# Encoder step: slot 0's probabilities turned ahead of the narrow projection, forget rows one slot later, sink rows built earlier on VectorE

**Profile.** One profiled execution on the slowest core, in us unless ns is written; L12 is line 12 of the kernel. 1 busy time (PEld: TensorE's weight loads), 2 busy tenths in 40 slices (PEclk: granted clock), 3 DMA queues, 4 the chain that ended last, 5 costly groups with the idle time before them and its releaser, 6 DMA issues.

```text
span 1074.2 us, 20385 instructions
## 1 busy us (share of the span) xinstructions
PE 1058.4 (99%) x7347; PEld 1043.9 (97%) x7347; DVE 676.3 (63%) x1260; ACT 538.6 (50%) x920; POOL 223.4 (21%) x361
## 2 busy tenths in 40 slices
PE   8899999999999999999999999999999999999998
PEld 8789899999999999999999999999999999999998
DVE  6877548777777763333987665667777777433364
ACT  5356455555555543333757544545555555433353
POOL 5600132222223320001310102222223333100000
PEclk9999999999999999999999999999999999999999
DMA  9623243555545555454454444265555555455442
GB/s 242 175 69 99 88 137 88 161 170 156 151 144 154 144 150 158 145 151 142 135 157 127 109 119 133 84 139 168 163 160 152 143 150 156 144 153 150 144 118 69
DMA packets 281926, 150.39 MB, mean 140 GB/s; under 512 B 5592, under 2 KB 278816, under 8 KB 281872
## 3 DMA queue, kind: packets, MB, share of 16 engines
q1 hardware_dynamic: 279184, 144.20, 47.5%
q0 software_dynamic: 2544, 5.40, 1.8%
q10 hardware_dynamic: 144, 0.05, 0.0%
HBM read 145.54 MB, written 4.08 MB: 139 GB/s over the span
## 4 chain that ended last, share of the span: by engine, by line
PE 94%; DVE 3%; ACT 1%; issue 1%; DMA 1%; POOL 0%; SPq 0%; DVEq 0%; POOLq 0%; ACTq 0%
PE bank L668 27%; PE bank L670 27%; PE bank L669 27%; PE bank L695 3%; PE bank L698 2%; PE bank L708 1%; PE bank L1039 1%; DMA raw<-in_w_att_in 1%; DVE wl L1480 1%; PE bank L941 1%; PE bank L902 1%; PE bank L724 0%; PE bank L1124 0%; PE bank L1126 0%; PE bank L1125 0%
## 5 line engine op out<-in xcount | busy, mean ns | idle before, releaser
L1480 DVE TENSOR_TENSOR wl<-raw,wh 128x1024 fp32r<-128x1024 f32 x270 | 332.3, 1231 | 250.4 <-ACT wh L1181 248.5
L668 PE MATMUL bank<-hH,wh 128*128 128x320 f32 x1280 | 399.7, 312 | 1.7 <-DVE mix L1528 1.5
L669 PE MATMUL bank<-hL,wh 128*128 128x320 f32 x1280 | 395.6, 309 | 0.0
L670 PE MATMUL bank<-hH,wl 128*128 128x320 f32 x1280 | 395.5, 309 | 0.0
L1181 ACT ACTIVATE wh<-raw 128x1024 fp32r<-128x1024 f32 x270 | 284.4, 1055 | 180.0 <-PE bank L670 166.6
L668 PEld LDWEIGHTS bank<-hH,wh 128*128 128x128 f32 x1280 | 240.5, 188 | 2.9 <-DVE mix L1528 1.7
L669 PEld LDWEIGHTS bank<-hL,wh 128*128 128x128 f32 x1280 | 240.5, 188 | 0.2
L670 PEld LDWEIGHTS bank<-hH,wl 128*128 128x128 f32 x1280 | 240.4, 188 | 0.0
L668 PE MATMUL bank<-hidden_hi,wh 128*128 128x320 f32 x720 | 223.5, 310 | 0.5 <-ACT mix L1369 0.5
L669 PE MATMUL bank<-hidden_lo,wh 128*128 128x320 f32 x720 | 222.5, 309 | 0.0
L670 PE MATMUL bank<-hidden_hi,wl 128*128 128x320 f32 x720 | 222.5, 309 | 0.0
(11 more groups left out here) (375 smaller groups left out, 1034.4 us busy)
## 6 DMA issues: line engine op xcount, KB each, us to landing
raw<-in_w_ffn_up SPq DMA_DIRECT2D x128, 512.0 KB, 4.1
raw<-in_w_ffn_down SPq DMA_DIRECT2D x64, 512.0 KB, 3.9
raw<-in_w_rec_in SPq DMA_DIRECT2D x24, 512.0 KB, 3.9
raw<-in_w_att_in SPq DMA_DIRECT2D x18, 512.0 KB, 4.8
raw<-in_w_ple_gate SPq DMA_DIRECT2D x16, 512.0 KB, 4.1
raw<-in_w_att_out SPq DMA_DIRECT2D x8, 512.0 KB, 3.7
raw<-in_w_rec_out SPq DMA_DIRECT2D x8, 512.0 KB, 4.1
raw<-in_w_ple SPq DMA_DIRECT2D x4, 512.0 KB, 3.5
```

The lines of the kernel that those rows point to most:

```text
L668: mmul(out, a, rh[:, k, :], start=first, stop=False)
L669: mmul(out, a, rl[:, k, :], start=False, stop=False)
L670: m = mmul(out, b, rh[:, k, :], start=False, stop=last)
L1480: V.tensor_tensor(wl[:, u % R, :], raw[:, u % R, :], wh[:, u % R, :].bitcast(F32), ALU.subtract).then_inc(lo_ready, 1)
```

**Starting point.**

| | before |
|---|---|
| median of 3 executions | 1079.49 us |
| fastest execution | 1077.99 us |
| profiled execution, time | 1075.87 us |
| profiled execution, span | 1074.2 us |
| PE busy (matmul) | 1058.4 us, 99% |
| DVE busy | 676.3 us, 63% |
| ACT busy | 538.6 us, 50% |
| POOL busy | 223.4 us, 21% |

**Computes.**

```python
def att_mixer(h, w_in, fox_fb, swa_sink, w_out, fox_cache, swa_cache):
    qa, ka, va, fa, qb, kb, vb = split_cols(h @ w_in, ATT_SIZES)
    ...
    logf = jax.nn.log_sigmoid(fa + fox_fb)       # 8 columns of w_in: the narrow projection
    ...
    oa = fox_prompt(qa, ka, va, logf)            # scores get cumsum(logf) of the query minus that of the key
    ob = swa_prompt(qb, kb, vb, sink)            # window of 3 chunks
    ...
    out = jnp.concatenate([oa.reshape(b, S, FOX_HEADS * HEAD_DIM), ob], axis=-1) @ w_out

def sink_attend(q, k, v, sink, valid):
    s = jnp.einsum('bnqhgd,bnkhd->bnhgqk', q, k) * (HEAD_DIM ** -0.5)
    m = jnp.maximum(jnp.max(s, axis=-1, keepdims=True), sk)          # sk: the head's sink
    e = jnp.exp(s - m)
    w = e / (jnp.sum(e, axis=-1, keepdims=True) + jnp.exp(sk - m))
    return jnp.einsum('bnhgqk,bnkhd->bnqhgd', w, v)
```

**Patch.** In the list of events slot 0's "PT" follows unit 6 directly, ahead of the two turns of the cache; "narrow" goes from behind unit 6 to behind slot 0's "PV", past unit 7; "lf" goes from in front of unit 9 to behind slot 1's values ("vt", 1). With the new order the banks are dealt anew. The steps that hang on these move along: the exponential and logarithm of the forget values run in slot 1's "PT" and not slot 0's, their difference behind slot 2's scores, and the split of the embedding (`peL`) behind slot 1's scores, with a wait for it on ScalarE ahead of the copy that overwrites its source. The seven small operations that lay out the sinks leave `cache_in` and run in two parts around the statistics of the first norm, where they also wait for the sinks' load.

```diff
--- before.py
+++ after.py
@@ -60,9 +60,9 @@
 def attention_events():
 
     e = [("cache", 4), ("u", 4), ("pe", 0), ("pe", 1), ("par", 0), ("u", 5),
-         ("S", 0), ("pe", 2), ("pe", 3), ("vt", 0), ("norm", 0), ("u", 6), ("narrow", 0), ("cache", 0), ("cache", 1),
-         ("PT", 0), ("S", 1), ("par", 2), ("par", 3), ("u", 7), ("norm", 1), ("PV", 0), ("cache", 2), ("cache", 3), ("o", 0), ("u", 8),
-         ("PT", 1), ("S", 2), ("lf", 0), ("u", 9), ("norm", 2), ("PV", 1), ("vt", 1), ("o", 1), ("u", 10)]
+         ("S", 0), ("pe", 2), ("pe", 3), ("vt", 0), ("norm", 0), ("u", 6), ("PT", 0), ("cache", 0), ("cache", 1),
+         ("S", 1), ("par", 2), ("par", 3), ("u", 7), ("norm", 1), ("PV", 0), ("narrow", 0), ("cache", 2), ("cache", 3), ("o", 0), ("u", 8),
+         ("PT", 1), ("S", 2), ("u", 9), ("norm", 2), ("PV", 1), ("vt", 1), ("lf", 0), ("o", 1), ("u", 10)]
     for s in range(2, 6):
         e += [("PT", s), ("S", s + 1)]
         e += [("u", 2 * s + 7), ("norm", s + 1)] if s < 5 else [("norm", s + 1), ("u", 2 * s + 7)]
@@ -1257,7 +1257,7 @@
                             A(peH[:].rearrange("p a t -> p (a t)"), pef[:].rearrange("p a t -> p (a t)"), ACT.Copy).then_inc(sem("pe_hi"), 1)
                     elif name == "PT":
                         pt_copy(i)
-                        if i == 0:
+                        if i == 1:
                             act.wait_ge(sem("lf_abs"), 1)
                             A(lfz[1], lfz[1], ACT.Exp, scale=-1.0).then_inc(sem("lf_exp"), 1)
                             act.wait_ge(sem("lf_exp"), 1)
@@ -1267,6 +1267,8 @@
                             A(FrowR[0:8, :], Frow, ACT.Copy)
                             A(FrowR[64:72, :], Frow, ACT.Copy).then_inc(sem("Frow_hi"), 1)
                     elif name == "vt":
+                        if i == 1:
+                            act.wait_ge(sem("pe_split"), 1)
                         tok_copy(name, i)
                     elif name == "narrow":
                         gi = gid("narrow0", 0)
@@ -1566,7 +1568,7 @@
                     bank_full(dve, gid("pt_s", s - 2))
                 if s == 0:
                     dve.wait_ge(sem("const2"), 1)
-                    dve.wait_ge(sem("sinks"), 2)
+                    dve.wait_ge(sem("sinks"), 3)
                 masks = [MFox[:, 2 * P:], MFox[:, P:]] * 2 + [MS[:]] if fox else [MSwa[:, P:], MSwa[:]] * 2 + [MFox[:, 0:P + TS]]
                 for i, (bk, c0, c, w) in enumerate(pieces(s)):
                     if i % 2 == 0:
@@ -1612,6 +1614,16 @@
                     bank_full(dve, gid("par", i))
                     n = (P, 96 + 8 * (i // 2))[i % 2]
                     V.tensor_copy((PC, NC)[i % 2][:, i // 2, 0:n], gbank(gid("par", i))[:, 0:n]).then_inc(sem("par_in"), 1)
+
+                def sink_rows(half):
+                    src = sinkb[:].rearrange("p (a b) -> p a b", b=2)[:, :, half:half + 1]
+                    rows = slice(64 * half, 64 * half + 64)
+                    V.tensor_copy(sink5[:, :, 2 * half:2 * half + 1], src)
+                    V.tensor_copy(sink5[:, :, 2 * half + 1:2 * half + 2], src)
+                    V.tensor_copy(sink5[rows, :, 4:5], src[rows]).then_inc(sem("sinks"), 1)
+                    if half:
+                        dve.wait_ge(sem("sinks"), 2)
+                        V.tensor_scalar(nsink5[:].rearrange("p a b -> p (a b)"), sink5[:].rearrange("p a b -> p (a b)"), -1.0, None, ALU.mult).then_inc(sem("sinks"), 1)
 
                 def x_in(j):
                     gi = gid("x", j)
@@ -1638,8 +1650,11 @@
                 dve.wait_ge(sem("narrow_hi"), 1)
                 V.tensor_tensor(wide0[:, :, 32:40], wnr[:, 0], wide0[:, :, 0:8].bitcast(F32), ALU.subtract)
                 V.tensor_tensor(wnL[:], wnr[:, 1], wnH[:].bitcast(F32), ALU.subtract).then_inc(sem("narrow_split"), 1)
+                dve.wait_ge(sem("ld_band"), 16 * 3)
+                sink_rows(0)
                 mean_square("mixpre0")
                 lo(4)
+                sink_rows(1)
                 rms_diagonal("mixpre0")
                 lo(5)
                 rms_rows("mixpre0")
@@ -1662,13 +1677,14 @@
                     elif name == "cache":
                         cache_in(i)
                     elif name == "narrow":
-                        dve.wait_ge(sem("pe_hi"), 1)
-                        V.tensor_tensor(peL[:].rearrange("p a t -> p (a t)"), pef[:].rearrange("p a t -> p (a t)"),
-                                        peH[:].rearrange("p a t -> p (a t)").bitcast(F32), ALU.subtract).then_inc(sem("pe_split"), 1)
                         narrow_rows(lfz)
                     elif name == "S":
                         scores_moved(i)
                         if i == 1:
+                            dve.wait_ge(sem("pe_hi"), 1)
+                            V.tensor_tensor(peL[:].rearrange("p a t -> p (a t)"), pef[:].rearrange("p a t -> p (a t)"),
+                                            peH[:].rearrange("p a t -> p (a t)").bitcast(F32), ALU.subtract).then_inc(sem("pe_split"), 1)
+                        elif i == 2:
                             dve.wait_ge(sem("lf_ln"), 1)
                             dve.wait_ge(sem("narrow_step0"), 4)
                             V.tensor_tensor(lfz[0], lfz[2], lfz[1], ALU.subtract).then_inc(sem("lf_ready"), 1)
@@ -1697,15 +1713,6 @@
                     for grp in range(2):
                         ins = V.tensor_copy(kcdup[64 * half:64 * half + 64, grp, :], gbank(gi)[64 * grp:64 * grp + 64, 0:P])
                 ins.then_inc(sem("cache_read"), 1)
-                for half in range(2):
-                    src = sinkb[:].rearrange("p (a b) -> p a b", b=2)[:, :, half:half + 1]
-                    rows = slice(64 * half, 64 * half + 64)
-                    V.tensor_copy(sink5[:, :, 2 * half:2 * half + 1], src)
-                    V.tensor_copy(sink5[:, :, 2 * half + 1:2 * half + 2], src)
-                    ins = V.tensor_copy(sink5[rows, :, 4:5], src[rows])
-                ins.then_inc(sem("sinks"), 1)
-                dve.wait_ge(sem("sinks"), 1)
-                V.tensor_scalar(nsink5[:].rearrange("p a b -> p (a b)"), sink5[:].rearrange("p a b -> p (a b)"), -1.0, None, ALU.mult).then_inc(sem("sinks"), 1)
 
             def sum_forget():
 
```

**Forecast.** TensorE was taken to set the time, with matmul 99% of the span. Gaps worth 1.5 and 4.9 us made 6.4 us, less 2.8 us given back: 3.6 us, for a forecast of 1075.5 us, range 1072 to 1079.

**Effect.** The kernel needs nearly the same time, 0.35% less.

The kernel after takes 1073.67 us (median of 7 executions, 1072.14 to 1074.51), the kernel before 1077.74 us: 4.07 us less, a ratio of 0.9965 with a 95% interval of 0.9956 to 0.9974. One of the seven executions of the kernel before took 1149.67 us and is left out of the ratio.

The account below looks back on a forecast made before the run.

Parts of the forecast that it names:

- The gap in front of unit 5: Unit 5 starts 1.53 us late behind the sink rows on VectorE; moving them to the norm's sums returns nearly 1.5 us.
- The second gap with the clock behind it: At slot 0's turns, bank waits of 1.77 and 1.46 us and some 1.7 us of clock loss go: about 4.9 us.
- What would be given back: New waits in slots 0 and 2 under the new order: about 0.5, 0.8 and 1.5 us, together 2.8 us.
- the second cache turn behind ScalarE's copy: In the new order this turn follows ScalarE's copy of a turn just made, costing about 0.8 us.
- The wait for slot 0's division: Slot 0's probabilities are wanted right behind unit 6 while VectorE is still dividing them: about 0.5 us.
- The wait for the forget rows' bank: Slot 2's last turn reuses that bank, which VectorE sums only behind slot 2's division: some 1.5 us up to the second scan.
- The waits around slot 0: Slot 0's turns lose bank waits of 1.77 and 1.46 us; new waits of about 0.5 and 0.8 us come back.
- the sum of 3.6 us: Over the eight slots, 6.4 us gained from both gaps less 2.8 us given back leaves 3.6 us.
- Behind the slots the work is the same: After the eight slots the kernel's work was said to be unchanged; no gain or loss was counted there.
- The strongest way to the other side: Logarithm, slot 2's exponentials, division and scans chain late; slots 2 and 3 wait 5 us or more, clock dips: about 1081 us.

**Why the prediction was right, and where its sizes were off.**

The main cause of the 4.07 us: TensorE stood still three times for 4.76 us in all (1.53, 1.77 and 1.46 us) while the first slots were worked off, for banks that VectorE copied out late, and ran the next matmuls at a lower clock. The new order and the earlier sink rows took that away and brought back shorter waits, listed with 1.71 us. Between two fixed points of TensorE's program the kernel gained 4.01 us; with the sink rows moved alone it gained 1.38 us, with the order changed alone 2.56 us.

1. The gap in front of unit 5, said to give back nearly 1.5 us, gave 1.38 us when the sink rows alone moved. At the norm's sums they cost TensorE nothing: it came to the spread of the norm without a wait.
2. The second gap with the clock behind it, said to be worth 4.9 us. Both waits went. The stretch from slot 1's scores to slot 0's values took 62.38 - 55.60 = 6.78 us before and 55.05 - 49.86 = 5.19 us after, with the same instructions, so the clock was worth 1.59 us against the 1.7 us said. The same stretch took 6.74 us with the sink rows alone moved, 6.75 us with the embedding's split alone moved and 5.19 us with the order alone changed. Moving that 1.48 us split alone removed 1.41 us of waiting and left the clock at 0.66; the rest needed the other order.
3. What would be given back, said to be 2.8 us, is the term that was mis-sized, above all the 0.8 us for the second cache turn behind ScalarE's copy: that wait was 0.36 us. The wait for slot 0's division was 0.41 us (said 0.5). The wait for the forget rows' bank, said to be 1.5 us, is listed with 0.94 us; from slot 2's first turn to slot 3's scores it made 1.30 us. For it VectorE's whole time from the division's end to the second scan was counted. That time was 1.41 us (74.30 to 75.71 us), but until about 74.8 us TensorE was still making the slot's first six turns. With the forget rows summed in an idle stretch of VectorE, that wait went, these turns became 1.16 us shorter and the way to slot 6's scores 1.07 us.
4. The listed waits and the clock add up to 3.23 + 1.59 - 1.71 = 3.11 us for the order alone, and the order alone brought 2.56 us. Starts in place of listed waits account for most of the other 0.55 us: slot 2's turns up to slot 3's scores took 0.97 us before and 2.26 us with the order alone, 1.29 us more where the list has 0.94. The rest lies in differences of 0.1 us and less.
5. In the whole change, from start to start, the gap in front of unit 5 gave 1.40 us (from the norm's spread to slot 0's scores 12.09 us before, 10.69 after; said 1.5). The waits around slot 0 gave 2.39 us net: from slot 0's to slot 1's scores it was 13.28 us before and 8.60 after, 4.68 us less, of which 2.29 us is the narrow projection, which moved behind (from slot 0's values to slot 1's turns 5.04 us before, 7.33 after); said were 3.2 less 1.3. The clock gave 1.59 us (said 1.7), and slot 2's turns took back 1.30 us (said 1.5); with 0.07 us lost in small pieces that is 4.01 us. So the sum of 3.6 us came near it partly by luck: a return that was said 0.7 us too large met a first gap and a clock that were said 0.2 us too large.
6. The time forecast, 1075.5 us, lay 1.8 us above the measured one, and most of that is the start: 3.6 us less from about 1079.1 us, near the median of the first three executions (1079.49 us), while the seven executions gave 1077.74 us.
7. "Behind the slots the work is the same" held for the work and not for all of the time. From slot 6's scores to the norm ahead of the first FFN all six profiled executions took 45.35 or 45.36 us. But the matmuls behind that norm ran slow in the profiled execution of the kernel after and cost 1.53 us; in that of the kernel before they did not. The same stretch was slow in some kernels and not in others, with the same waits of 0.6 and 1.7 us ahead of it. It widens every comparison of medians here by more than some of the parts compared: with the order alone the median was 1073.68 us, as low as with both parts, though its trace shows the 1.6 us in front of unit 5 again; the mean clock of its executions, 0.999 to 1.0 against 0.998 in five of the seven with both parts, would make up for it.

The Trainium skill, in "TensorE: Matmul & The Clock Gate", "What's actually happening", says that the chip's watch on TensorE's activity runs free of the program, so that one kernel has a different number of slow matmuls at its start from run to run. The traces fit that, away from the start, but do not prove it: with the same waits and the same work the stretch took 2.75 us in the profiled execution of one kernel and 4.28 us in that of another, and no two executions of one kernel were traced.

The strongest way to the other side, a late chain of logarithm, exponentials and division that would hold slots 2 and 3 for 5 us, did not come. Slot 2's first turn started at 73.86 us without a wait to speak of, and the 1.30 us in slot 2's turns were all.

**What to carry to other kernels.**

Where an in-order engine hands out buffers in turn, a wait is often not for the data but for the buffer's last reader; look up which group had the buffer before, and what stands ahead of that reader on its own engine. When an order is changed, deal the buffers anew on paper and look for the new last reader, and count only the part of its work that the waiting engine does not cover with its own. To tell parts of a small gain from each other, measure from start to start, between two fixed instructions of the bounding engine, and do not add up listed waits (0.94 us in the list was 1.30 us here): a change of clock elsewhere can be larger than the part, as the 1.53 us here against 1.38 us.

**What the hardware showed.**

The granted clock fell behind short waits, and not each time. Around slot 0's turns, with waits of 1.77 and 1.46 us, TensorE was busy 2.00 of 5 us, and the next 5 us ran at 0.66 in the kernel before, part of them at the lower of the clock's two levels (1.2 and 2.4 GHz); with the split of the embedding moved alone the waits were 0.36 and 1.46 us, TensorE was busy 3.18 of 5 us and the clock still fell to 0.66. At the norm ahead of the first FFN waits of 0.6 and 1.7 us led to slow matmuls (0.47 us each against 0.31) in four of the six kernels' profiled executions. One wait of 1.53 us, from 37 to 38.6 us in the kernel before, left the clock at 1.00.
